# HGRN heads in groups of three instead of two, with shared scratch buffers

## The chip, the cores and the metric

The program runs on all 8 cores of one Trainium2 chip. Each core works on one prompt of 2048 tokens and on 16 samples of 8 tokens, with the same weights; the cores exchange nothing. The metric is the device time of one execution in microseconds, that of the slowest core.

## What is computed

One layer of a decoder trunk with a pooling mixer, an HGRN2 mixer and a gated feed-forward part. The change is in the HGRN2 mixer, which works head by head (8 heads of 128 channels) in chunks of 64 tokens:

```python
q = heads(jax.nn.silu(z_q)); f = lb + (1.0 - lb) * jax.nn.sigmoid(z_f)
k = heads(1.0 - f); logf = heads(jnp.log(f)); v = heads(z_i)
b = jnp.cumsum(logf, axis=2)                 # within a chunk
qd, kd, kt = q * jnp.exp(b), k * jnp.exp(-b), k * jnp.exp(b[:, :, -1:] - b)
att = jnp.where(causal, jnp.einsum('bnthk,bnshk->bnhts', qd, kd), 0.0)
o_intra = jnp.einsum('bnhts,bnshv->bnthv', att, v)
# over the chunks, one after another:
#   s = exp(b at the chunk's end) * s + kt^T v ;  o_inter = qd . s_before
o = o * lax.rsqrt(jnp.mean(jnp.square(o), axis=-1, keepdims=True) + RMS_EPS)
o = o.reshape(B, L, D_HGRN) * hgrn_norm_w * jax.nn.silu(z_og)
```

The heads are independent of each other; the chunks of a head are not.

## The kernel before

Activations stand transposed, channels on partitions and tokens along the free axis. A core takes its tokens in three passes: 768, 768, and 512 with the 128 sample tokens behind them. In each pass come the HGRN heads, the pooling mixer, the merge, the first layer norm, the feed-forward part and the second layer norm. The HGRN stage splits a pass into token groups of at most 512 columns: 512 and 256 in passes 0 and 1, 512 alone in pass 2.

`head_stream` (line 563) is one head on one token group, written as a generator. Its stages are: four projections on PE, of the forget gate f, of q, of the output gate and of v, each followed by an ACT operation; two ACT Identities that make the gate (in `rP`) and k (in `Fk`) from the tanh of f; one DVE scan per chunk into `P`, the running product of the gate; a reciprocal; the products `KD`, `KT` (on POOL) and `QD`; the masked attention `AM` out of PSUM bank 4; a transpose of `KT` into `KTT`; the state steps, one per chunk (eight for 512 columns, four for 256), each a DVE update on line 628 of the head's 128x128 state, an ACT copy of it and the kv matmul (`kv_mm`) of the step after next, in bank 6 or 7; the output matmuls into bank 5; an RMS norm in many small DVE operations; and a broadcast by matmul with the final products. The other matmuls rotate through banks 0 to 3. A wait is kept for each bank as a whole, not for parts of it.

`zip_run` (line 703) takes several such generators and advances each by one `yield` in turn, so that all heads of a round are in the same stage and their instructions alternate on each engine's queue. Every engine works its queue in order. A round here is one token group of one pair of heads: head sets `HS[0]` and `HS[1]` are their scratch buffers. In the last token group of pass 2 one more generator goes along, a chain of the pair's two sample streams on the set `SS`, one after the other; a sample stream has about as many yields as a main one, so the second of them starts about when the main heads end. Each sample stream loads a state of 1 MB, updates it and stores it.

Weights come in units of 1 MB in float32 (256 columns of `w_in`; a head needs two). `next_unit` (line 432) hands out the next one and keeps `lookahead` more on their way. In pass 0 `_load` brings a unit to one of two staging buffers, ACT casts it into one of the `WBF` ring's buffers, and a later transfer stores the cast unit in HBM; in passes 1 and 2 the cast unit of 512 KB is loaded from there into the ring. All transfers are issued by one queue, SP's, in the order of the program. A cast stands in ACT's queue where `next_unit` is called, ahead of the round's other work.

Helpers record all instructions, so a line of the profile is the helper's: L351, L353, L356, L359 and L377 are DVE operations (L356 also POOL), L363 and L365 ACT, L368 matmuls, L371 transposes, L374 scans, L394 reciprocals, L103 transfers.

Of the kernel before, what the change touches and what calls it, by code (L numbers as in the profile page):

```python
# [6 lines left out]
F32 = mybir.dt.float32  # L7
BF16 = mybir.dt.bfloat16
# [172 lines left out]
def build_nc():  # L181
# [29 lines left out]
    with es:  # L211
        K = Trk(nc)
        T = K.tok
        sb = lambda n, s, d=F32: es.enter_context(nc.sbuf_tensor(n, list(s), d))
        ARENA_F = 52000
        arena = sb("arena", [128, ARENA_F], F32)
        apos = [0]

        def carve_at(off, nel, dt):
            nb = nel * (2 if dt == BF16 else 4)  # L220
            assert off % 4 == 0
            a = arena[:, off // 4:(off + nb + 3) // 4]
            if dt == BF16:
                a = a.bitcast(BF16)[:, :nel]
            return a

        def carve(nel, dt):
            off = apos[0]
            nb = (nel * (2 if dt == BF16 else 4) + 63) // 64 * 64
            apos[0] += nb  # L230
            assert apos[0] <= ARENA_F * 4, "arena overflow"
            return carve_at(off, nel, dt)

        v3 = lambda a, n0: a.rearrange("p (a b) -> p a b", a=n0)
# [17 lines left out]
        def mk_set(wd, nt, nm):  # L252
            S_ = HSet()
            S_.Fa = carve(wd, F32); S_.tFa = T(nm + "Fa")
            S_.Fk = carve(wd, F32); S_.tFk = T(nm + "Fk")
            S_.P = carve(wd, F32); S_.tP = T(nm + "P")
            S_.rP = carve(wd, F32); S_.trP = T(nm + "rP")
            S_.Qs = carve(wd, F32); S_.tQs = T(nm + "Qs")
            S_.KD = carve(wd, BF16); S_.tKD = T(nm + "KD")
            S_.KT = carve(wd, BF16); S_.tKT = T(nm + "KT")  # L260
            S_.QD = carve(wd, BF16); S_.tQD = T(nm + "QD")
            S_.VT = v3(carve(wd, BF16), nt); S_.tVT = T(nm + "VT")
            S_.SG = carve(wd, F32); S_.tSG = T(nm + "SG")
            S_.AM = v3(carve(wd, BF16), nt); S_.tAM = T(nm + "AM")
            S_.KTT = v3(carve(wd, BF16), nt); S_.tKTT = T(nm + "KTT")
            S_.O32 = S_.rP; S_.tO32 = S_.trP
            S_.OSQ = S_.KT; S_.tOSQ = S_.tKT
            S_.BM = v3(S_.Qs, nt); S_.tBM = S_.tQs
            S_.tBM2 = T(nm + "BM2")
            S_.RSs = carve(16, F32); S_.tRSs = T(nm + "RSs")  # L270
            S_.toks = [S_.tFa, S_.tFk, S_.tP, S_.trP, S_.tQs, S_.tKD, S_.tKT, S_.tQD, S_.tVT, S_.tSG, S_.tAM, S_.tKTT, S_.tRSs]
            return S_

        HS = [mk_set(512, 4, "A"), mk_set(512, 4, "B")]
        SS = mk_set(128, 1, "S")
        for i_, S_ in enumerate(HS):
            S_.SBFC = v3(carve(9 * 128, BF16), 9); S_.tSBFC = T("SBFC%d" % i_)
# [3 lines left out]
        S0 = v3(carve(16 * 128, F32), 16); tS0 = T("S0")  # L281
        S0B = v3(carve(16 * 128, BF16), 16); tS0B = T("S0B")
        VEXP = v3(carve(16 * 128, BF16), 16); tVEXP = T("VEXP")
        hg_toks = HS[0].toks + HS[1].toks + SS.toks + [tS0, tS0B, tVEXP]
        rc_end = apos[0]
        apos[0] = rc_off
        ZP = carve(528, F32); tZP = T("ZP")
# [16 lines left out]
        rc_end = max(rc_end, apos[0])  # L304
        apos[0] = rc_end
        STG = [carve(2048, F32) for _ in range(2)]; tSTG = [T("STG%d" % i) for i in range(2)]
        WBF = [carve(2048, BF16) for _ in range(6)]; tWBF = [T("WBF%d" % i) for i in range(6)]
        CONS = carve(464, F32); tCONS = T("CONS")
        SMALL = carve(64, F32); tSMALL = T("SMALL")
        IDB = carve(128, BF16); ONESB = carve(128, BF16); tCB = T("CB")  # L310
# [24 lines left out]
        PS = [es.enter_context(nc.psum_tensor("PS%d" % i, [128, 512], F32)) for i in range(8)]  # L335
# [22 lines left out]
        def STT(out, in0, sc, in1, op0, op1, r=(), w=()):  # L358
            K.op("dve", lambda e: e.scalar_tensor_tensor(out=out, in0=in0, scalar=sc, in1=in1, op0=op0, op1=op1), r, w)  # L359

        def ACT(out, in_, func, r=(), w=(), scale=1.0, bias=None):
            if bias is None:
                K.op("act", lambda e: e.activation(out=out, in_=in_, func=func, scale=scale), r, w)  # L363
            else:
                K.op("act", lambda e: e.activation(out=out, in_=in_, func=func, scale=scale, bias=bias), r, w)  # L365

        def MM(out, lhsT, rhs, start, stop, r=(), w=()):
            K.op("pe", lambda e: e.matmul(out, lhsT=lhsT, rhs=rhs, start=start, stop=stop), r, w)  # L368
# [35 lines left out]
        def flush_spill():  # L404
            _, sid_, nel_, b_, bt_ = spill_q.pop(0)
            K.dma(d_scr[sid_][:, :nel_], b_[:, :nel_], bt_, False, w=[scr_tok[sid_]])

        def _load(ap, nel, sid=None, from_scr=False):
            i = wctr[0]
            wctr[0] += 1  # L410
            b, bt = WBF[i % 6], tWBF[i % 6]
            if from_scr:
                while spill_q:
                    flush_spill()
                K.dma(b[:, :nel], d_scr[sid][:, :nel], bt, True, r=[scr_tok[sid]])
                return b, bt
            j = sctr[0]
            sctr[0] += 1
            s_, st = STG[j % 2], tSTG[j % 2]
            K.dma(s_[:, :nel], ap, st, True)  # L420
            ACT(b[:, :nel], s_[:, :nel], AF.Copy, r=[st], w=[bt])
            if sid is not None:
                scr_tok[sid] = T("scr%d" % sid)
                spill_q.append((i, sid, nel, b, bt))
            while spill_q and i - spill_q[0][0] >= 2:
                flush_spill()
            return b, bt
# [4 lines left out]
        def next_unit(lookahead=2):  # L432
            while len(wloaded) < 1 + lookahead and wq:
                wloaded.append(_load(*wq.pop(0)))
            return wloaded.pop(0)
# [112 lines left out]
        for ps_ in range(NPASS):  # L548
            last = ps_ == NPASS - 1
            base, plen = PASSES[ps_]  # L550
# [12 lines left out]
            def head_stream(h, B, c0, n, is_s):  # L563
                qf, tqf, vo, tvo = units[h]
# [37 lines left out]
                if not is_s:  # L602
                    ACT(B.SBFC[:, 0, :], S32x[0][:, h, :], AF.Copy, r=[tS32h[0][h]], w=[B.tSBFC])
                    if KVMODE == "batch":
                        for c in range(nch):
                            ti, hf = c // 2, c % 2
                            bi = B.kvb[c // 4]
                            sl = PS[bi][:, (c % 4) * 128:(c % 4 + 1) * 128]
                            MM(sl, B.KTT[hf * 64:(hf + 1) * 64, ti, :], B.VT[hf * 64:(hf + 1) * 64, ti, :], True, True, r=[B.tKTT, B.tVT], w=[tPS[bi]])
                        yield  # L610
                    def kv_mm(c):
                        ti, hf = c // 2, c % 2
                        bi = 6 + c % 2
                        sl = PS[bi][:, (2 * B.sidx + (c // 2) % 2) * 128:(2 * B.sidx + (c // 2) % 2 + 1) * 128]
                        MM(sl, B.KTT[hf * 64:(hf + 1) * 64, ti, :], B.VT[hf * 64:(hf + 1) * 64, ti, :], True, True, r=[B.tKTT, B.tVT], w=[tPS[bi]])

                    if KVMODE != "batch":
                        kv_mm(0)
                        kv_mm(1)
                    for c in range(nch):  # L620
                        if KVMODE == "batch":
                            bi = B.kvb[c // 4]
                            sl = PS[bi][:, (c % 4) * 128:(c % 4 + 1) * 128]
                        else:
                            bi = 6 + c % 2
                            sl = PS[bi][:, (2 * B.sidx + (c // 2) % 2) * 128:(2 * B.sidx + (c // 2) % 2 + 1) * 128]
                        si, so = c % 2, (c + 1) % 2
                        STT(S32x[so][:, h, :], S32x[si][:, h, :], B.P[:, c * 64 + 63:c * 64 + 64], sl, ALU.mult, ALU.add,
                            r=[tS32h[si][h], B.tP, tPS[bi]], w=[tS32h[so][h]])
                        ACT(B.SBFC[:, c + 1, :], S32x[so][:, h, :], AF.Copy, r=[tS32h[so][h]], w=[B.tSBFC])  # L630
                        if KVMODE != "batch" and c + 2 < nch:
                            kv_mm(c + 2)
                        yield
                    po, tpo = pbank() if KVMODE == "batch" else (PS[5], tPS[5])
                    for ti in range(ntile):
                        MM(po[:, ti * 128:(ti + 1) * 128], B.VT[:, ti, :], B.AM[:, ti, :], True, False, r=[B.tVT, B.tAM], w=[tpo])
                        for hf in range(2):
                            c = 2 * ti + hf
# [53 lines left out]
                yield  # L692

            def get_units(h):
                qf_, tqf = next_unit()
                vo_, tvo = next_unit()
                units[h] = (v3(qf_, 8), tqf, v3(vo_, 8), tvo)

            def chain(*gs):
                for g_ in gs:  # L700
                    yield from g_
# [12 lines left out]
                        except StopIteration:  # L714
                            gens.remove(g_)

            for hp in range(4):
                h0, h1 = 2 * hp, 2 * hp + 1
                get_units(h0)
                get_units(h1)  # L720
                for ti_, (c0_, n_, _) in enumerate(ptgs):
                    gl = [head_stream(h0, HS[0], c0_, n_, False), head_stream(h1, HS[1], c0_, n_, False)]
                    if last and ti_ == len(ptgs) - 1:
                        gl.append(chain(head_stream(h0, SS, plen, 128, True), head_stream(h1, SS, plen, 128, True)))
                    zip_run(gl)
            if last:
                for h in range(8):
# [239 lines left out]
```

How the kernel before makes its waits and increments, by code:

```python
        def run(e, name):  # L140
            seen = {}
            for o in ops[name]:
                for d in o.deps:
                    if d[0] == "e":
                        sem, val, key = esem[d[1].eng], d[1].val, d[1].eng
                    else:
                        sem, val, key = d[1].dsem, d[2], id(d[1])
                    if seen.get(key, 0) >= val:
                        continue
                    e.wait_ge(sem, val)
                    seen[key] = val
                if o.fn is None:
                    continue
                ins = o.fn(e)
                if o.dtok is not None:
                    ins.then_inc(o.dtok.dsem, 16)
                elif o.inc:
                    ins.then_inc(esem[name], 1)
```

## Time and profile before

| | us |
|---|---|
| median of 2 runs | 2596.58 (2595.23 to 2597.92) |
| profiled execution, own time | 2587.95 |
| its span, slowest core (core 0) | 2586.4 |
| spans of the 8 cores | 2556.2 to 2586.4 |
| mean granted TensorE clock, core 0 | 0.738 of full speed |
| PE busy | 1392.4 (54%) |
| DVE busy | 1072.4 (41%) |
| ACT busy | 692.0 (27%) |
| POOL busy | 180.8 (7%) |
| transfers, share of 16 engines | 30.5% |

The busy shares are means over the whole span. The heads of a pass take the stretches from about 87 to 414 us, 981 to 1317 us and 1780 to 2147 us.

### The profile page before, as it was taken

How to read it: one execution, taken by the hardware profiler on the slowest of the kernel's cores; microseconds unless marked ns; L12 is line 12 of the kernel's file. 1: busy time of each engine (PE TensorE's matmuls, PEld its weight loads, DVE VectorE, ACT ScalarE, POOL GpSimd, SP SyncE). 2: the span in 40 equal slices, each digit the busy share in tenths (PEclk: the TensorE clock that was granted, in tenths of full speed). 3: DMA queues.
4: the chain of work that ended last, by engine and by line, in shares of the span. 5: the costliest groups of instructions: out<-in, count | busy, mean ns of one | idle time of the engine just before them, and what ended most of it. 6: DMA issues, size and time to landing. Idle time of an engine off the chain costs nothing.

```text
span 2586.4 us, 31064 instructions; the slowest of 8 cores (2556.2 to 2586.4 us)
## 1 busy us (share of the span) xinstructions
PE 1392.4 (54%) x9240; PEld 799.8 (31%) x9240; DVE 1072.4 (41%) x2663; ACT 692.0 (27%) x1180; POOL 180.8 (7%) x156
## 2 busy tenths in 40 slices
PE   0454452467279734553539649763344432672992
PEld 0232231234145412332315326432122221341551
DVE  1354653312522154546552432235565563225225
ACT  3344334333245222332312121012232221112101
POOL 0010110011000000001101000000211210010000
PEclk9666665688689866666669869886566565796996
DMA  7422025466268712000012302303221314330331
GB/s 223 145 98 71 28 82 195 133 206 200 80 219 278 247 51 77 33 33 33 5 37 87 118 29 102 97 34 114 62 69 66 98 34 46 73 127 31 115 107 41
DMA packets 102547, 253.73 MB, mean 98 GB/s; under 512 B 24176, under 2 KB 46960, under 8 KB 92144
## 3 DMA queue, kind: packets, MB, share of 16 engines
q1 hardware_dynamic: 102384, 251.75, 30.5%
q8 instruction: 78, 1.28, 0.2%
q14 instruction: 85, 0.70, 0.1%
HBM read 197.20 MB, written 54.52 MB: 97 GB/s over the span
## 4 chain that ended last, share of the span: by engine, by line
PE 38%; DVE 23%; DMA 13%; issue 13%; ACT 9%; POOL 2%; DVEq 1%; SPq 1%; ACTq 0%; POOLq 0%
PE PS L368 38%; DVE arena L356 11%; ACT arena L363 7%; DVE arena L359 4%; DVE arena L374 3%; DMA arena<-xT 3%; DMA arena<-wada 3%; DVE arena L353 2%; ACT arena L365 2%; DMA arena<-win 2%; POOL arena L356 2%; DMA arena<-wd 1%; DMA zps<-arena 1%; DVEq L150 1%; DMA arena<-wscr 1%
## 5 line engine op out<-in xcount | busy, mean ns | idle before, releaser
L368 PE MATMUL PS<-arena 128*128 128x512 bf16 (+5 forms) x9104 | 1375.1, 311 | 1167.0 <-ACT arena L363 413.8
L368 PEld LDWEIGHTS PS<-arena 128*128 128x128 bf16 x9104 | 788.4, 105 | 1752.4 <-issue 1378.2
L363 ACT ACTIVATE arena<-PS 128x512 f32<-128x512 f32 (+8 forms) x588 | 266.4, 470 | 1148.0 <-PE PS L368 835.7
L363 ACT ACTIVATE arena<-arena 128x128 bf16<-128x128 f32 (+5 forms) x431 | 337.1, 808 | 564.7 <-DVE arena L359 140.9
L356 DVE TENSOR_TENSOR arena<-arena 128x4 f32<-128x4 f32 (+15 forms) x713 | 329.7, 471 | 68.5 <-ACT arena L363 23.5
L356 POOL TENSOR_TENSOR arena<-arena 128x512 bf16<-128x512 f32 (+6 forms) x152 | 180.6, 1190 | 2115.8 <-DVE arena L356 1616.7
L356 DVE TENSOR_TENSOR arena<-arena,PS 128x512 bf16<-128x512 f32 (+1 forms) x212 | 117.7, 555 | 316.0 <-PE PS L368 221.8
L359 DVE SCALAR_TENSOR_TENSOR arena<-arena,PS 128x128 f32<-128x128 f32 (+2 forms) x352 | 129.1, 394 | 271.2 <-ACT arena L363 197.4
L374 DVE TENSOR_TENSOR_SCAN arena<-arena 128x64 f32<-128x64 f32 (+1 forms) x384 | 89.3, 254 | 235.9 <-ACT arena L365 213.1
L359 DVE SCALAR_TENSOR_TENSOR arena<-PS,arena 128x512 f32<-128x512 f32 x92 | 57.9, 629 | 188.9 <-PE PS L368 162.8
L365 ACT ACTIVATE arena<-arena 128x512 f32<-128x512 f32 (+4 forms) x136 | 89.7, 695 | 120.6 <-DVE arena L353 118.9
L394 DVE RECIPROCAL arena<-arena 128x512 f32<-128x512 f32 (+2 forms) x48 | 112.8, 2385 | 0.4
L353 DVE TENSOR_SCALAR arena<-arena 128x512 f32<-128x512 f32 (+11 forms) x183 | 72.8, 398 | 82.6 <-ACT arena L365 34.5
L359 DVE SCALAR_TENSOR_TENSOR arena<-arena 128x4 f32<-128x4 f32 (+6 forms) x252 | 83.6, 333 | 26.6 <-DVE arena L356 3.1
L351 DVE TENSOR_SCALAR arena<-PS 128x4 f32<-128x4 f32 (+5 forms) x60 | 13.7, 234 | 133.0 <-PE PS L368 133.0
L356 DVE TENSOR_TENSOR arena<-PS,arena 128x512 bf16<-128x512 f32 (+3 forms) x64 | 30.1, 470 | 23.6 <-PE PS L368 20.5
L351 DVE TENSOR_SCALAR arena<-PS,arena 128x17 f32<-128x17 f32 x48 | 11.3, 235 | 66.0 <-PE PS L368 62.3
L377 DVE COPY arena<-arena 128x16 f32<-128x16 f32 x40 | 7.0, 174 | 63.6 <-ACT arena L363 62.0
L351 DVE TENSOR_SCALAR arena<-arena 128x4 f32<-128x4 f32 (+11 forms) x137 | 27.5, 214 | 8.9 <-DVE arena L353 0.3
L371 PE MATMUL PS<-arena 128*128 128x128 bf16 x136 | 22.5, 299 | 10.9 <-POOL arena L356 10.9
L377 DVE CAST arena<-arena 128x4 bf16<-128x4 f32 (+4 forms) x50 | 21.6, 432 | 4.5 <-DMA arena<-consts 3.9
L363 ACT ACTIVATE arena<-PS,arena 128x512 bf16<-128x512 f32 (+2 forms) x24 | 13.5, 563 | 36.6 <-PE PS L368 35.5
(8 smaller groups left out, 17.6 us busy)
## 6 DMA issues: line engine op xcount, KB each, us to landing
arena<-wscr SPq DMA_DIRECT2D x112, 512.0 KB, 4.4
wscr<-arena SPq DMA_DIRECT2D x56, 512.0 KB, 9.0
arena<-win SPq DMA_DIRECT2D x26, 1024.0 KB, 8.1
arena<-wada SPq DMA_DIRECT2D x24, 1024.0 KB, 6.2
arena<-xT SPq DMA_DIRECT2D x32, 384.0 KB, 6.9
arena<-wg SPq DMA_DIRECT2D x11, 1024.0 KB, 7.8
arena<-wu SPq DMA_DIRECT2D x11, 1024.0 KB, 8.5
arena<-wd SPq DMA_DIRECT2D x16, 704.0 KB, 6.3
```

The lines of the kernel that those rows point to most:

```text
L150: e.wait_ge(sem, val)
L351: K.op(eng, lambda e: e.tensor_scalar(out=out, in0=in0, scalar1=s1, scalar2=None, op0=op0), r, w)
L353: K.op(eng, lambda e: e.tensor_scalar(out=out, in0=in0, scalar1=s1, scalar2=s2, op0=op0, op1=op1), r, w)
L356: K.op(eng, lambda e: e.tensor_tensor(out=out, in0=in0, in1=in1, op=op), r, w)
L359: K.op("dve", lambda e: e.scalar_tensor_tensor(out=out, in0=in0, scalar=sc, in1=in1, op0=op0, op1=op1), r, w)
L363: K.op("act", lambda e: e.activation(out=out, in_=in_, func=func, scale=scale), r, w)
L365: K.op("act", lambda e: e.activation(out=out, in_=in_, func=func, scale=scale, bias=bias), r, w)
L368: K.op("pe", lambda e: e.matmul(out, lhsT=lhsT, rhs=rhs, start=start, stop=stop), r, w)
L371: K.op("pe", lambda e: e.transpose(out=out, in_=in_, identity=IDB), r, w)
L374: K.op("dve", lambda e: e.tensor_tensor_scan(out=out, data0=d0, data1=d1, initial=1.0, op0=ALU.mult, op1=ALU.add), r, w)
L377: K.op(eng, lambda e: e.tensor_copy(out=out, in_=in_), r, w)
L394: K.op("dve", lambda e: e.reciprocal(out=out, in_=in_), r, w)
```

## The change

The heads are taken in groups of 3, 3 and 2 in place of four pairs. A third head set is added, and to make room four of a set's buffers are put on top of others: `P` on `Fa` (the tanh, read by the two Identities), `AM` on `Fk`, `KTT` on `KD`, and `SG` becomes bf16. The kv matmuls of a head use one slot of 128 columns in banks 6 and 7. The ring `WBF` has 7 buffers in place of 6, and inside the heads one unit is kept ahead in place of two. In pass 2 the samples of a group still form one chain, now of three.

```diff
-            S_.P = carve(wd, F32); S_.tP = T(nm + "P")
+            S_.P = S_.Fa; S_.tP = S_.tFa
...
-            S_.SG = carve(wd, F32); S_.tSG = T(nm + "SG")
-            S_.AM = v3(carve(wd, BF16), nt); S_.tAM = T(nm + "AM")
-            S_.KTT = v3(carve(wd, BF16), nt); S_.tKTT = T(nm + "KTT")
+            S_.SG = carve(wd, BF16); S_.tSG = T(nm + "SG")
+            S_.AM = v3(S_.Fk.bitcast(BF16)[:, :wd], nt); S_.tAM = S_.tFk
+            S_.KTT = v3(S_.KD, nt); S_.tKTT = S_.tKD
...
-        HS = [mk_set(512, 4, "A"), mk_set(512, 4, "B")]
+        HS = [mk_set(512, 4, "A"), mk_set(512, 4, "B"), mk_set(512, 4, "C")]
...
-        WBF = [carve(2048, BF16) for _ in range(6)]; tWBF = [T("WBF%d" % i) for i in range(6)]
+        WBF = [carve(2048, BF16) for _ in range(7)]; tWBF = [T("WBF%d" % i) for i in range(7)]
...
-            b, bt = WBF[i % 6], tWBF[i % 6]
+            b, bt = WBF[i % 7], tWBF[i % 7]
...
-                        sl = PS[bi][:, (2 * B.sidx + (c // 2) % 2) * 128:(2 * B.sidx + (c // 2) % 2 + 1) * 128]
+                        sl = PS[bi][:, B.sidx * 128:(B.sidx + 1) * 128]
...
             def get_units(h):
-                qf_, tqf = next_unit()
-                vo_, tvo = next_unit()
+                qf_, tqf = next_unit(1)
+                vo_, tvo = next_unit(1)
...
-            for hp in range(4):
-                h0, h1 = 2 * hp, 2 * hp + 1
-                get_units(h0)
-                get_units(h1)
+            for grp in ((0, 1, 2), (3, 4, 5), (6, 7)):
+                for h_ in grp:
+                    get_units(h_)
                 for ti_, (c0_, n_, _) in enumerate(ptgs):
-                    gl = [head_stream(h0, HS[0], c0_, n_, False), head_stream(h1, HS[1], c0_, n_, False)]
+                    gl = [head_stream(h_, HS[i_], c0_, n_, False) for i_, h_ in enumerate(grp)]
                     if last and ti_ == len(ptgs) - 1:
-                        gl.append(chain(head_stream(h0, SS, plen, 128, True), head_stream(h1, SS, plen, 128, True)))
+                        gl.append(chain(*[head_stream(h_, SS, plen, 128, True) for h_ in grp]))
                     zip_run(gl)
```

What this does to the order shows best on DVE at the state steps of the first round of pass 0. PS4 is the attention's bank, PS6 and PS7 are those of the kv matmuls; s_pe in the brackets is a wait for PE, s_act one for ACT, s_dve one for DVE itself. Before, with two heads:

```order
L356 TENSOR_TENSOR arena<-PS4,arena 128x512 [waits s_pe] x2
L359 SCALAR_TENSOR_TENSOR arena<-arena,PS6 128x128 [waits s_pe] x2
L359 SCALAR_TENSOR_TENSOR arena<-arena,PS7 128x128 [waits s_dve,s_pe,s_act] x2
L359 SCALAR_TENSOR_TENSOR arena<-arena,PS6 128x128 [waits s_dve]
L359 SCALAR_TENSOR_TENSOR arena<-arena,PS6 128x128 [waits s_dve,s_pe,s_act]
L359 SCALAR_TENSOR_TENSOR arena<-arena,PS7 128x128 [waits s_dve,s_act]
L359 SCALAR_TENSOR_TENSOR arena<-arena,PS7 128x128 [waits s_dve,s_pe,s_act]
```

The same place now, with three heads:

```order
L356 TENSOR_TENSOR arena<-PS4,arena 128x512 [waits s_pe,s_dve] x3
L359 SCALAR_TENSOR_TENSOR arena<-arena,PS6 128x128 [waits s_pe] x3
L359 SCALAR_TENSOR_TENSOR arena<-arena,PS7 128x128 [waits s_dve,s_pe,s_act] x3
L359 SCALAR_TENSOR_TENSOR arena<-arena,PS6 128x128 [waits s_dve]
L359 SCALAR_TENSOR_TENSOR arena<-arena,PS6 128x128 [waits s_dve,s_pe]
L359 SCALAR_TENSOR_TENSOR arena<-arena,PS6 128x128 [waits s_dve,s_pe,s_act]
L359 SCALAR_TENSOR_TENSOR arena<-arena,PS7 128x128 [waits s_dve,s_act]
L359 SCALAR_TENSOR_TENSOR arena<-arena,PS7 128x128 [waits s_dve,s_pe,s_act] x2
```

A step had one update with a wait for PE and one without; it now has two with and one without.

The second place is ACT in pass 0, from the end of one group's last round (256 columns) to the start of the next group's first round; the rows with 128x2048 are the casts of weight units. Before:

```order
L363 ACTIVATE arena<-PS 128x256 x5
L363 ACTIVATE arena<-arena 128x128 x10
L363 ACTIVATE arena<-PS 128x256 x4
L363 ACTIVATE arena<-arena 128x2048 x4
L363 ACTIVATE arena<-PS 128x512 x4
L365 ACTIVATE arena<-arena 128x512 x2
L363 ACTIVATE arena<-PS 128x512
```

And now, between the first and the second group:

```order
L363 ACTIVATE arena<-PS 128x256 x7
L363 ACTIVATE arena<-arena 128x128 x15
L363 ACTIVATE arena<-PS 128x256 x6
L363 ACTIVATE arena<-arena 128x2048 x6
L363 ACTIVATE arena<-PS 128x512 x6
L365 ACTIVATE arena<-arena 128x512 x2
L363 ACTIVATE arena<-PS 128x512
```

Six casts in place of four stand ahead of the round, and six evictions of f and q projections in place of four stand ahead of the first Identities.

## Rows read from the trace of the kernel before

**Rows 1.** The page, part 4: the chain that ended last, by engine.

```profile
PE 38%; DVE 23%; DMA 13%; issue 13%; ACT 9%; POOL 2%; DVEq 1%; SPq 1%; ACTq 0%; POOLq 0%
```

**Rows 2.** Stage windows: us, busy us (x instructions) of PE, PEld, DVE, ACT, POOL.

```profile
171.00:254.00 83.00, 39.25 (x297) 24.25 (x295) 46.15 (x136) 30.84 (x66) 8.52 (x8) 0.65 0.20 70
...
1866.00:1960.00 94.00, 39.20 (x296) 22.46 (x296) 54.03 (x162) 23.99 (x56) 16.36 (x10) 0.61 0.22 68
```

**Rows 3.** Timeline, a 512-column round of pass 1: start, us, engine, [idle before, releaser].

```profile
1070.39 0.60 ACT L363 ACTIVATE arena<-PS 128x512 f32<-128x512 f32 x1 [2.09 <-PE PS L368]
1072.18 0.60 ACT L363 ACTIVATE arena<-PS 128x512 f32<-128x512 f32 x1 [1.19 <-PE PS L368]
...
1074.40 1.51 ACT L365 ACTIVATE arena<-arena 128x512 f32<-128x512 f32 x2
1075.37 0.69 DVE L374 TENSOR_TENSOR_SCAN arena<-arena 128x64 f32<-128x64 f32 x2 [9.65 <-ACT arena L365]
...
1077.26 4.15 DVE L374 TENSOR_TENSOR_SCAN arena<-arena 128x64 f32<-128x64 f32 x14 [1.20 <-ACT arena L365]
...
1081.32 6.54 DVE L394 RECIPROCAL arena<-arena 128x512 f32<-128x512 f32 x2
1087.78 3.29 DVE L356 TENSOR_TENSOR arena<-arena 128x512 bf16<-128x512 f32 x4
...
1092.50 0.69 DVE L356 TENSOR_TENSOR arena<-PS,arena 128x512 bf16<-128x512 f32 x1 [0.84 <-PE PS L368]
```

**Rows 4.** Timeline, the same round: state updates on DVE.

```profile
1093.14 0.35 DVE L359 SCALAR_TENSOR_TENSOR arena<-arena,PS 128x128 f32<-128x128 f32 x1
...
1095.32 0.60 DVE L359 SCALAR_TENSOR_TENSOR arena<-arena,PS 128x128 f32<-128x128 f32 x2 [0.58 <-PE PS L368]
...
1096.51 0.60 DVE L359 SCALAR_TENSOR_TENSOR arena<-arena,PS 128x128 f32<-128x128 f32 x2 [0.58 <-ACT arena L363]
```

**Rows 5.** Timeline, the same round from the output matmuls to its end.

```profile
1103.20 1.09 ACT L363 ACTIVATE arena<-PS 128x512 bf16<-128x512 f32 x2 [0.94 <-PE PS L368]
...
1105.60 1.08 ACT L363 ACTIVATE arena<-PS 128x512 bf16<-128x512 f32 x2 [1.31 <-PE PS L368]
1105.71 0.16 DVE L351 TENSOR_SCALAR arena<-PS 128x4 f32<-128x4 f32 x1 [3.90 <-PE PS L368]
...
1114.02 0.96 DVE L356 TENSOR_TENSOR arena<-arena 128x4 f32<-128x4 f32 x2
...
1117.74 1.61 DVE L359 SCALAR_TENSOR_TENSOR arena<-arena 128x512 bf16<-128x512 f32 x2
```

**Rows 6.** Timeline, DVE alone, the 256-column round behind it.

```profile
1126.75 3.34 DVE L394 RECIPROCAL arena<-arena 128x256 f32<-128x256 f32 x2
1130.00 1.78 DVE L356 TENSOR_TENSOR arena<-arena 128x256 bf16<-128x256 f32 x4
...
1132.74 0.42 DVE L356 TENSOR_TENSOR arena<-PS,arena 128x256 bf16<-128x256 f32 x1 [0.63 <-PE PS L368]
...
1149.31 1.08 DVE L359 SCALAR_TENSOR_TENSOR arena<-arena 128x256 bf16<-128x256 f32 x2
```

**Rows 7.** Timeline, start of pass 0: the last casts of weight units on ACT.

```profile
80.33 1.91 ACT L363 ACTIVATE arena<-arena 128x2048 bf16<-128x2048 f32 x1 [3.77 <-DMA arena<-win]
...
84.89 1.91 ACT L363 ACTIVATE arena<-arena 128x2048 bf16<-128x2048 f32 x1 [2.66 <-DMA arena<-win]
```

**Rows 8.** Timeline, pass 2, second pair: ends of sample streams, loads of units (SPq).

```profile
1868.31 4.10 SPq L103 DMA_DIRECT2D arena<-wscr  x4
...
1872.36 19.05 PE L368 MATMUL PS<-arena 128*128 128x128 bf16 x146 [6.94 <-POOL arena L356]
...
1873.43 0.35 DVE L359 SCALAR_TENSOR_TENSOR arena<-arena 128x128 bf16<-128x128 f32 x1
...
1943.51 0.35 DVE L359 SCALAR_TENSOR_TENSOR arena<-arena 128x128 bf16<-128x128 f32 x1
...
1967.83 0.35 DVE L359 SCALAR_TENSOR_TENSOR arena<-arena 128x128 bf16<-128x128 f32 x1
```

More of the change, by code:

```diff
@@ L214, in build_nc @@
         sb = lambda n, s, d=F32: es.enter_context(nc.sbuf_tensor(n, list(s), d))
-        ARENA_F = 52000
+        ARENA_F = 53200
         arena = sb("arena", [128, ARENA_F], F32)
@@ L270, in mk_set @@
             S_.RSs = carve(16, F32); S_.tRSs = T(nm + "RSs")
-            S_.toks = [S_.tFa, S_.tFk, S_.tP, S_.trP, S_.tQs, S_.tKD, S_.tKT, S_.tQD, S_.tVT, S_.tSG, S_.tAM, S_.tKTT, S_.tRSs]
+            S_.toks = [S_.tFa, S_.tFk, S_.trP, S_.tQs, S_.tKD, S_.tKT, S_.tQD, S_.tVT, S_.tSG, S_.tRSs, S_.tBM2]
             return S_
-        HS = [mk_set(512, 4, "A"), mk_set(512, 4, "B")]
+        HS = [mk_set(512, 4, "A"), mk_set(512, 4, "B"), mk_set(512, 4, "C")]
         SS = mk_set(128, 1, "S")
@@ L283, in build_nc @@
         VEXP = v3(carve(16 * 128, BF16), 16); tVEXP = T("VEXP")
-        hg_toks = HS[0].toks + HS[1].toks + SS.toks + [tS0, tS0B, tVEXP]
+        hg_toks = HS[0].toks + HS[1].toks + HS[2].toks + SS.toks + [tS0, tS0B, tVEXP]
         rc_end = apos[0]
@@ L625, in head_stream @@
                             bi = 6 + c % 2
-                            sl = PS[bi][:, (2 * B.sidx + (c // 2) % 2) * 128:(2 * B.sidx + (c // 2) % 2 + 1) * 128]
+                            sl = PS[bi][:, B.sidx * 128:(B.sidx + 1) * 128]
                         si, so = c % 2, (c + 1) % 2
```

## Prediction

> **What bounds the kernel now.** I read the page's chain first: no engine owns it, PE has 38%, DVE 23%, and 13% each go to transfers and to time without a visible cause [rows 1]. So the stage that changes has to be read by itself. The HGRN stage runs in rounds of two heads. The stage windows show what a pair of rounds is made of [rows 2]: in 83 us of pass 0 PE is busy 39, DVE 46, ACT 31 us; in the last pass, with the sample streams, DVE is busy 54 of 94. Nothing is full, DVE is the fullest. The timeline of one round then shows why [rows 3 to 5]: all streams of a round stand in the same stage at the same time, so DVE waits for projections, runs scans, reciprocals and products without a gap, ping-pongs with PE over the state, waits for PE and ACT, and finishes with a long run of small operations. A round is one chain through these stages. The reader should look for two kinds of time in it: stages whose length is per head (a third head lengthens them by half), and waits that are per round (a third head gets them free). The change pays off only by the second kind.
>
> **A 512-column round, third head added.** The pair's round runs from 1075.37 - 9.65 = 1065.72 to 1117.74 + 1.61 = 1119.35, 53.6 us [rows 3, 5]. Step by step:
> - Projections. The first scan needs the first head's forget gate, which ACT computes behind the silu of the last head's q. Two more projections come ahead, at 1072.18 - 1070.39 = 1.79 each [rows 3]: +3.6. PE's slow first projections of a burst are paid once, as now.
> - The alias of P on Fa. A scan now overwrites what the second Identity still reads. Today the scan started 0.97 us into the two Identities of 1.51 us [rows 3]; it will wait for the second: +0.75. The other aliases (AM on Fk, KTT on KD, bf16 SG) wait for operations that are finished several steps earlier, inside the same round or long before the next; I cost them at nothing, and 0.5 us a round if that cover is gone.
> - Scans. The second head's scans begin 1.89 after the first head's; a third head starts another 1.89 later, then 20 scans at 4.15/14 = 0.30 remain in place of 14: +3.7.
> - Reciprocal 6.54/2 = +3.3; products 3.29/2 = +1.65 [rows 3]. Pure DVE time.
> - Masked attention. One PSUM bank serves all heads, so each further head costs a wait and the product, 0.84 + 0.69 [rows 3]: +1.5.
> - State steps. Now a step of two heads takes 1096.51 - 1095.32 = 1.19, two updates in a row and 0.58 of waiting for PE [rows 4]. The wait is per neighbour, not per round: the update of the second head reads a bank whose last write is the first head's kv matmul of the step after next, which waits for the first head's update. The new instruction order shows the same wait at the second and at the third head, none at the first. Two updates in a row last 0.60, one alone 0.35, so the second starts 0.25 behind the first, and from the start of an update to that of the head that waits for it are 1.19 - 0.25 = 0.94. Six of the eight steps have this wait (their kv matmul two steps on exists), two add only 0.25: 6 x 0.94 + 0.5 = +6.1. A third head is dearer here than each of the first two (1.19/2 = 0.6 a step).
> - Output. The one bank PS5 is evicted head by head, 1105.60 - 1103.20 = 2.4 apart [rows 5], of which some 0.3 is covered by the longer last steps: +2.1.
> - RMS norm. From 1105.71 to 1114.02 + 0.96 DVE works through both heads' small operations, 9.27 us [rows 5]; half of it: +4.6. They depend on each other in each head and run head after head, so nothing is filled up.
> - One more final product: +0.8.
>
> The sum is +28.1, against 26.8 for half a pair's round. The third head is not cheaper than the first two.
>
> On the banks: the wait of 0.84 at the attention product and those at the state steps [rows 3, 4] come from banks that all heads share. The Trainium skill (Perfetto Trace Analysis, Optimizing Tensor Performance, Matmuls) wants independent matmul groups rotated through different banks, so that one's eviction overlaps the next one's matmuls. The trace agrees with it; a kernel that followed it here would pay 0.7 in place of 1.5 and 2.4 in place of 6.1, and the sum above would be 23.6.
>
> **A 256-column round.** It takes 1149.31 + 1.08 - 1119.35 = 31.0 us [rows 5, 6]. The same list: reciprocal 1.67, products 0.89, attention 0.63 + 0.42, state steps 2 x 0.94 + 2 x 0.25 = 2.4, output 1.3, small operations some 4.2 (nearly as many ns each as at 512), and for projections, alias, scans and final product half of the 8.85 us above, 4.4: +15.9, against 15.5 for half the round.
>
> **Passes 0 and 1.** Four pairs of T = 53.6 + 31.0 = 84.7 become two groups of T + 44.0 and one pair of T + 1.3 (the alias): 3T + 89.3 in place of 4T, **+4.6 us** in each pass. As an estimate with its ends: a group could be 5 us better or worse, 10 us a pass, and half as much in the shorter rounds of pass 2.
>
> **Pass 2.** It has one 512 round per group, beside which the sample streams of the group's heads run one after another. With a sample beside it a pair's round takes from 1873.43 + 0.35 to 1943.51 + 0.35, 70.1 us, 16.5 more than without; a sample alone takes until 1967.83 + 0.35, 24.3 us [rows 8]. Only one sample per group has main heads beside it. Now four run hidden and four alone; afterwards three and five: 24.3 - 16.5 = +7.8. The main heads: 2 x 28.1 + 0.75 - 53.6 = +3.4. Together **+11.2**.
>
> **Weights.** Three heads hold six units and the ring has seven, so only one unit is ahead instead of two. In pass 0 each unit is a DMA and a cast on ACT, in order ahead of the round's tanh. The casts at the start come 84.89 - 80.33 = 4.6 apart [rows 7]; seven instead of six stand there: +4.6, and as the four PSUM banks are full by then, two projections come after that on a PE that has idled, some 3.1 each where I counted 1.79: +2.7. At the second group six casts stand where four stood; two are staged and take 3.8, four more come 4.6 apart, 22 us after ACT is free. The third head's longer tail, the broadcast and the first projection cover some 17 of it and the banks hold four projections: +2 (0 to 9). One unit fewer is cast ahead for the modulation matmuls after the heads, a stretch that runs at the pace of these units: +4.6. Sum **+13.9**. In passes 1 and 2 a unit is 512 KB without cast. In pass 1 its loads start as soon as the last projections of a group are done, most of a round early: nothing, save +1 at the pass's start, where the third head needs the fifth unit. In pass 2 they are issued behind the store of the last sample's state, four in 4.10 us just ahead of the new round's matmuls [rows 8]; the third head's first projection needs the fourth of six: +1.5 at two groups and +1 at the start, **+4**. The seventh buffer elsewhere: the loads stand in the same order behind the same ACT work, nothing.
>
> **Sum.** Pass 0: 4.6 + 13.9; pass 1: 4.6 + 1; pass 2: 11.2 + 4; together **+39 us**. The profiled execution took 2587.95 us (span 2586.4), so 2627 for one like it; the median of the runs is 8.6 us higher, 2596.58, and the measured time should be **2636 us**, 1.5% slower. A change under about 2%, 52 us, can't be told from none here: the bounds are 2545 and 2648.
>
> **Rivals.**
> - *The idle time is per round after all.* Then a third head costs only its DVE work: 46.15/2 = 23 of the 44 in a group [rows 2], and in the same share 14.7 of the 28.1 in a pass-2 round. Four groups save 21 each, two rounds 13.4 each, 111 us: 39 - 111 = -72, **2525**. For it: DVE is idle for 37 of 83 us [rows 2]. Against it: the waits that I can name are per head, and the order shows the wait at the state step twice. A rule of the Trainium skill (Perfetto Trace Analysis, Optimization Strategy) speaks for this case: stages with different limits may gain by being interleaved. Here the heads stand in the same stage, so the trace bears it out for the sample streams only, whose share gets smaller. Chance 0.09.
> - *The weight ring binds* (the other side of my forecast: slower by over 2%). With one unit ahead the second and third head's projections wait for units that are loaded at the group's start. If in passes 1 and 2 they come at pass 0's pace of 4.6 [rows 7], the fourth unit is some 8 us late in two groups of pass 2, the fifth some 10 at pass 1's start, and the second group of pass 0 pays 9 instead of 2: 13 + 9 + 7 = 29 more, **2665**. It decides from 13 us beyond my +39. For it: PE and ACT wait for nothing else at a pass's start; against: four loads went out in 4.10 us and the matmuls behind them ran on without a gap for 19 us [rows 8]. Chance 0.27, with the groups' upper ends in it.
>
> The forecast has 0.64. Range: downward the groups' end (4 x 5 + 2 x 3 = 26) and loads that all hide (18) give 2592; upward the weight ring's case and a little of the groups' end, 2668: **2592 to 2668**. The first rival and what lies beyond the ends are left out, 2 in 10. Faster 0.09, same 0.64, slower 0.27.
>
> **What would show it.** Right: a state step of some 2.1 us with two waits per step; three-head rounds of about 82 and 47 us; eight sample streams in pass 2 of which five stand alone; first tanh of pass 0 some 5 us later. Wrong: a three-head group below 120 us, which means that the stages of the heads drifted apart and filled each other's waits; or PE waiting for DMA at the start of groups, which is the weight ring.

## The result and the profile after

The kernel with groups of three takes 2640.37 us (median), the one before 2594.72 us, measured beside it: 45.7 us more, where +39 us and 2636 us were forecast. The ratio is 1.0191, 95% interval 1.016 to 1.0221, which is 1.9% slower or some 50 us. The profiled executions took 2641.88 us (span 2640.3) and 2587.95 us, 54 us apart. In some executions the cores of one die show a lower granted clock and the time is some per cent longer, so ratios leave these out, and of two kernels below that have few others (the earlier kv matmul with three heads, two lanes out of phase; medians of all executions 2593.03 and 2704.81) only the others are given.

The chain of the page, by engine, answers to [rows 1]: again no engine owns it.

```profile
PE 36%; DVE 24%; DMA 14%; issue 12%; ACT 10%; POOL 2%; DVEq 1%; SPq 1%; ACTq 0%; POOLq 0%
```

The next rows are DVE in the second group's 512-column round of pass 1, with the last row of the round before it and of the round behind it. They answer to [rows 3 to 6]: start, us, engine, in brackets the idle time before and who ended it.

```profile
1130.47 1.67 DVE L359 SCALAR_TENSOR_TENSOR arena<-arena 128x256 bf16<-128x256 f32 x3
1145.37 0.68 DVE L374 TENSOR_TENSOR_SCAN arena<-arena 128x64 f32<-128x64 f32 x2 [13.23 <-ACT arena L365]
...
1154.95 9.75 DVE L394 RECIPROCAL arena<-arena 128x512 f32<-128x512 f32 x3
1164.61 5.35 DVE L356 TENSOR_TENSOR arena<-arena 128x512 bf16<-128x512 f32 x6
...
1173.67 0.34 DVE L359 SCALAR_TENSOR_TENSOR arena<-arena,PS 128x128 f32<-128x128 f32 x1
...
1178.25 0.61 DVE L359 SCALAR_TENSOR_TENSOR arena<-arena,PS 128x128 f32<-128x128 f32 x2 [0.59 <-PE PS L368]
1179.37 0.35 DVE L359 SCALAR_TENSOR_TENSOR arena<-arena,PS 128x128 f32<-128x128 f32 x1 [0.52 <-PE PS L368]
1180.30 0.61 DVE L359 SCALAR_TENSOR_TENSOR arena<-arena,PS 128x128 f32<-128x128 f32 x2 [0.58 <-ACT arena L363]
...
1194.51 0.34 DVE L351 TENSOR_SCALAR arena<-PS 128x4 f32<-128x4 f32 x2 [5.93 <-PE PS L368]
...
1211.23 2.46 DVE L359 SCALAR_TENSOR_TENSOR arena<-arena 128x512 bf16<-128x512 f32 x3
...
1257.04 1.67 DVE L359 SCALAR_TENSOR_TENSOR arena<-arena 128x256 bf16<-128x256 f32 x3
```

The round runs from 1132.14 to 1213.69, **81.55 us** (81.7 forecast), the 256-column round behind it to 1258.71, **45.0** (46.9). Cut at the same operations as the pair's round [rows 3 to 5], the stages grew like this:

| stretch | pair | three | grown by | forecast |
|---|---|---|---|---|
| end of the last round to first scan (projections, alias) | 9.65 | 13.23 | 3.6 | 4.35 |
| scans | 5.95 | 9.58 | 3.6 | 3.7 |
| reciprocals | 6.46 | 9.66 | 3.2 | 3.3 |
| products and masked attention, to the first state update | 5.36 | 9.06 | 3.7 | 3.15 |
| state steps and output, to the first small operation | 12.57 | 20.84 | 8.3 | 8.2 |
| small operations, to the final product | 12.03 | 16.72 | 4.7 | 4.6 |
| final product | 1.61 | 2.46 | 0.85 | 0.8 |

The state step has two waits, one for each further head, and a step's period is 1180.30 - 1178.25 = 2.05 us here.

Pass 0 and the weight units, answering to [rows 7]: the last cast before the first tanh, then the first three casts and the last one at the second group's start, with the matmuls and the scan behind them.

```profile
90.05 1.91 ACT L363 ACTIVATE arena<-arena 128x2048 bf16<-128x2048 f32 x1 [4.39 <-DMA arena<-win]
91.87 2.04 ACT L363 ACTIVATE arena<-PS 128x512 f32<-128x512 f32 x4
...
199.23 3.71 ACT L363 ACTIVATE arena<-arena 128x2048 bf16<-128x2048 f32 x2
208.31 1.91 ACT L363 ACTIVATE arena<-arena 128x2048 bf16<-128x2048 f32 x1 [5.38 <-DMA arena<-win]
...
224.28 1.91 ACT L363 ACTIVATE arena<-arena 128x2048 bf16<-128x2048 f32 x1 [4.06 <-DMA arena<-win]
...
226.82 15.87 PE L368 MATMUL PS<-arena 128*128 128x512 bf16 x136 [5.58 <-ACT arena L363]
...
234.40 0.69 DVE L374 TENSOR_TENSOR_SCAN arena<-arena 128x64 f32<-128x64 f32 x2 [20.38 <-ACT arena L365]
```

ACT waits for the load. PE has four projections in its four banks and goes on when the first tanh, which stands behind the casts, has emptied one; DVE waits for both. DVE idles 20.38 us at this boundary where it idles 13.23 at the same place of pass 1, whose units need no cast.

Pass 2, second group, answering to [rows 8]: ends of sample streams and the group's loads.

```profile
1952.52 5.15 SPq L103 DMA_DIRECT2D arena<-wscr  x6
...
1957.64 0.35 DVE L359 SCALAR_TENSOR_TENSOR arena<-arena 128x128 bf16<-128x128 f32 x1
...
1961.27 1.89 PE L368 MATMUL PS<-arena 128*128 128x512 bf16 x8 [0.70 <-DMA arena<-wscr]
...
1963.80 19.39 PE L368 MATMUL PS<-arena 128*128 128x512 bf16 x184 [0.64 <-DMA arena<-wscr]
...
2059.74 0.35 DVE L359 SCALAR_TENSOR_TENSOR arena<-arena 128x128 bf16<-128x128 f32 x1
2084.69 0.35 DVE L359 SCALAR_TENSOR_TENSOR arena<-arena 128x128 bf16<-128x128 f32 x1
```

The group's round with its first sample takes 2060.09 - 1957.99 = 102.1 us, a sample alone 24.95. PE waits for weights only 0.70 and 0.64.

Between the stages stand memsets of one column on DVE, so the length of the heads' stage can be read off in every kernel. Here are those ahead of and behind pass 0's heads.

```profile
57.27 0.06 DVE L347 MEMSET arena<- 128x1 f32 x1
...
432.25 0.06 DVE L347 MEMSET arena<- 128x1 f32 x1 [0.20 <-DVE arena L359]
```

From before to after: pass 0 356.1 to 375.0, modulation and pooling behind it 94.1 to 100.6, pass 1 345.2 to 348.6, pass 2 383.6 to 409.1 us.

### The profile page after: what moved, and what is told of

It is laid out like the page before. It is cut to its first block, busy times and chain, and to the rows that moved or that the text cites. A ratio compares the mean times of both kernels' runs of the same rounds, so it can differ in the third digit from the quotient of the medians.

```text
span 2640.3 us, 31131 instructions; the slowest of 8 cores (2606.9 to 2640.3 us)
## 1 busy us (share of the span) xinstructions
PE 1394.8 (53%) x9240; PEld 799.5 (30%) x9240; DVE 1084.3 (41%) x2663; ACT 692.8 (26%) x1180; POOL 176.2 (7%) x156
## 4 chain that ended last, share of the span: by engine, by line
PE 36%; DVE 24%; DMA 14%; issue 12%; ACT 10%; POOL 2%; DVEq 1%; SPq 1%; ACTq 0%; POOLq 0%
PE PS L368 36%; DVE arena L356 12%; ACT arena L363 7%; DVE arena L359 5%; DMA arena<-win 3%; ACT arena L365 3%; DVE arena L374 3%; DMA arena<-wada 3%; DVE arena L353 2%; DMA arena<-xT 2%; DMA arena<-wd 2%; POOL arena L356 2%; DMA arena<-wscr 2%; DVEq L150 1%; DMA arena<-spT 1%
## 5 line engine op out<-in xcount | busy, mean ns | idle before, releaser
L368 PE MATMUL PS<-arena 128*128 128x512 bf16 (+6 forms) x9104 | 1377.8, 311 | 1221.2 <-ACT arena L363 415.6
L356 DVE TENSOR_TENSOR arena<-arena 128x4 f32<-128x4 f32 (+16 forms) x713 | 338.5, 483 | 75.9 <-ACT arena L363 30.4
L356 DVE TENSOR_TENSOR arena<-arena,PS 128x512 bf16<-128x512 f32 (+3 forms) x212 | 116.6, 555 | 314.4 <-PE PS L368 214.9
L363 ACT ACTIVATE arena<-PS,arena 128x512 bf16<-128x512 f32 (+2 forms) x24 | 13.5, 563 | 36.7 <-PE PS L368 35.3
```

The source lines that it names most:

```text
L356: K.op(eng, lambda e: e.tensor_tensor(out=out, in0=in0, in1=in1, op=op), r, w)
```

## Experiments

**Where the time lies.** The first run puts only pass 2 back into pairs, the second all passes, so that the aliases and the seven unit buffers remain; the third has only the alias of P, in the kernel before.

```diff
-            for grp in ((0, 1, 2), (3, 4, 5), (6, 7)):
+            for grp in (((0, 1), (2, 3), (4, 5), (6, 7)) if last else ((0, 1, 2), (3, 4, 5), (6, 7))):
```

> The changed kernel, with groups of three heads in passes 0 and 1 but pairs in pass 2; everything else as changed. Theory (the sum's way: in pass 2 the samples that run alone cost most, five instead of four): the heads' stage of pass 2 goes from 409 back to some 387 us (384 before, plus 3 for the alias), so 2640 - 22 = 2618. Rival (the ring: in pass 2 the units are loaded behind the last sample's store with only one ahead): one unit stays ahead, so the stage stays above 395 and the time above 2627.

Measured 2619.14 us, ratio to before 1.01 (1.0073 to 1.0128): theory. By the memsets the heads' stage of pass 2 takes 389.6 us.

```diff
+            for grp in ((0, 1), (2, 3), (4, 5), (6, 7)):
```

> The changed kernel with pairs in all passes: the aliases, the bf16 gate, the ring of seven with one unit ahead and the third (idle) head set remain. Theory: the three heads themselves cost most of it; what remains is the alias, 8 x 1.3 + 4 x 0.75 = 13 us, and some 3 for the ring, so 2595 + 16 = 2611. Rival (the ring binds, or the aliases do): it stays above 2625.

Measured 2606.83, ratio 1.0046 (1.0031 to 1.006): near the theory, not the rival.

```diff
+                S_.P = S_.Fa; S_.tP = S_.tFa
```

> The kernel before with P put on Fa and nothing else. Theory: the first scan of a round waits for the second Identity, 0.75 us in a 512 and 0.54 in a 256 round, 8 of each and 4 more in pass 2: 2595 + 13 = 2608; with the 2607 of all that remains when the third head is taken out, that leaves nothing for the ring with pairs. Rival (the scans queue behind each other anyway, and the ring of seven with one unit ahead costs the 10 us): 2595 to 2598.

Measured 2610.41, ratio 1.0061 (1.0041 to 1.008): theory. The differences of the ratios, times 2595: three heads in pass 2 cost 24 us, in passes 0 and 1 together 14, and what stays with pairs 12 (by the intervals uncertain by some 11, 8 and 4), together the 50 of the ratio. The alias of P alone gives 16 (11 to 21), so it covers that remainder. One unit ahead in place of two adds nothing to the sum when two heads use it, but it moves time: beside the run with the alias alone pass 0's heads take 357.1 in place of 363.3 us, the modulation and pooling behind them 101.4 in place of 95.1.

**Is the wait at the state step one of the bank and paid per head?** The kv matmul of a step is issued before the update of the step ahead of it, and so writes the bank that no head's update reads in this turn. In groups of three and in pairs:

```diff
                         kv_mm(0)
-                        kv_mm(1)
...
+                        if KVMODE != "batch" and c + 1 < nch:
+                            kv_mm(c + 1)
                         si, so = c % 2, (c + 1) % 2
...
-                        if KVMODE != "batch" and c + 2 < nch:
-                            kv_mm(c + 2)
```

> The changed kernel with the kv matmul of a step issued one step earlier in the program (ahead of the update of the step before it, in place of behind the update two steps before), so that no head's update reads a bank that its neighbour has just had written. Theory (the neighbour's wait of 0.94 us per further head is what makes the state steps long): a step of three heads falls from 2.1 to some 1.1 us, 4.9 us less in a 512 round and 1.0 in a 256 round of three, 2.8 in the two rounds of a pair: 14.6 in each of passes 0 and 1, 12 in pass 2, together 41, so 2599. Rival (the wait is for ACT's copy of the state, as the profile names ACT in half of the rows): no change, 2640.

The two executions that count took 2570.03 and 2576.53 us, too few for an interval.

> The kernel before with the same earlier kv matmul. Theory: a step of two heads falls from 1.19 to some 0.85 us, 2.1 us less in a 512 round and 0.7 in a 256 round: 11 us in each of passes 0 and 1, 8.4 in pass 2, so 2595 - 31 = 2564. Rival (ACT's copy): no change, 2595. Between this and the run with three heads: if the earlier kv gains more with three heads than with two, the shared bank's wait is per head.

Measured 2560.8, ratio 0.9878 (0.9825 to 0.9931). DVE of the first run, from the first state update to the first small operation:

```profile
1142.59 0.34 DVE L359 SCALAR_TENSOR_TENSOR arena<-arena,PS 128x128 f32<-128x128 f32 x1
1143.44 0.35 DVE L359 SCALAR_TENSOR_TENSOR arena<-arena,PS 128x128 f32<-128x128 f32 x1 [0.51 <-PE PS L368]
1144.31 6.13 DVE L359 SCALAR_TENSOR_TENSOR arena<-arena,PS 128x128 f32<-128x128 f32 x22 [0.52 <-PE PS L368]
1156.36 0.34 DVE L351 TENSOR_SCALAR arena<-PS 128x4 f32<-128x4 f32 x2 [5.93 <-PE PS L368]
```

Of 24 updates 22 run without a gap, 0.28 us each, where in the kernel after two of three waited 0.5 to 0.6. The stretch takes 1156.36 - 1142.59 = 13.8 us, 20.84 in the kernel after. The edit gives three heads some 66 us and pairs 34 (from 2594.72). With three heads that is more than the theory's 41, since a step falls to 3 x 0.28 = 0.84 us and not to 1.1. The memsets agree: the heads' stages of the three passes are 21.9, 20.5 and 25.7 us shorter with three heads, 12.4, 16.5 and 11.5 with pairs. So the wait belongs to the neighbour, as the prediction had it. With pairs this one moved call beats the kernel before. Three heads without the wait (2570 and 2577) still don't beat pairs without it (2560.8), so the wait is not all that keeps the third head from paying; part of that difference is the alias.

**Is it the lockstep that leaves a third head without gain?** Passes 0 and 1 run in lanes: each head set takes its next head as soon as it has finished one, and a lane starts some turns late (a turn is one step of every lane; a head has 28 + 22 = 50). Pass 2 runs in pairs. Two lanes use the buffers of the kernel before and are 12 turns apart, three lanes those of the kernel after, 17 apart:

```diff
+            def lane(i_, heads):
+                for h_ in heads:
+                    get_units(h_)
+                    for (c0_, n_, _) in ptgs:
+                        yield from head_stream(h_, HS[i_], c0_, n_, False)
...
+            if not last:
+                zip_run([late(17 * i_, lane(i_, range(i_, 8, 3))) for i_ in range(3)])
```

> The kernel before; in passes 0 and 1 each head set runs its own chain of heads and token groups without a common end of a round, and the second set starts 12 yields behind the first, so that the two heads of the chip's attention stand in different stages. Pass 2 as before. Theory (a round is one chain because all its heads stand in the same stage): the waits are filled by the other head's work, a pair's two rounds fall from 84.7 us towards DVE's busy 46, say 62 to 70, 4 pairs in 2 passes: 2595 - 150, 2410 to 2480. Rival (the queues are worked in order, so a head's wait blocks its neighbour's work too, and nothing is filled): above 2560.

The theory fell: the one execution that counts took 2626.86 us, more than the kernel before. A state update in one lane, and what stands ahead of it in ACT's queue:

```profile
1102.79 0.35 DVE L359 SCALAR_TENSOR_TENSOR arena<-arena,PS 128x128 f32<-128x128 f32 x1 [0.24 <-DVE arena L359]
...
1105.63 0.60 ACT L363 ACTIVATE arena<-PS 128x512 f32<-128x512 f32 x1 [3.58 <-PE PS L368]
1106.12 0.30 ACT L363 ACTIVATE arena<-arena 128x128 bf16<-128x128 f32 x1
1106.52 0.35 DVE L359 SCALAR_TENSOR_TENSOR arena<-arena,PS 128x128 f32<-128x128 f32 x1 [3.38 <-ACT arena L363]
```

The update at 1106.52 overwrites the state that the copy of 1106.12 reads, so it comes behind that copy. The copy stands on ACT behind the other lane's tanh, which waits 3.58 us for its projection. Here the waits are not filled but passed from lane to lane, since each engine takes its instructions in the order written. No other offset was tried with two lanes.

> The changed kernel's buffers and ring; in passes 0 and 1 three chains (heads 0, 3, 6; 1, 4, 7; 2, 5), each 17 yields behind the one before; pass 2 in pairs. Theory (the third head pays only where the heads stand in different stages): faster than two chains out of phase, DVE's 46 us a pair nearly reached, 50 to 58: 2350 to 2420. Rival (shared banks and in-order queues): not below the run with two chains.

Measured 2511.27, ratio **0.9682** (0.9659 to 0.9705). The direction was right, the size was not.

Three runs ask what did it. One has the same three lanes without an offset (0 for 17), one an offset of 9.

> The same three lanes as in the run three out of phase, but all starting together, so without the offset and still without a common start of each group. Theory (it is the offset that fills the waits): one turn through the three lanes costs what it costs in the changed kernel, 375.0/150 = 2.50 us in pass 0 and 348.6/150 = 2.32 in pass 1, over 150 turns, against 309.7/167 = 1.85 and 299.2/167 = 1.79 out of phase: 65 + 49 more than 2511, some 2626 (2605 to 2635). Rival (what helped was that no group waits for its slowest head, or the weights' loads are spread): stays at 2490 to 2520.

Measured 2625.58, ratio 1.0084 (1.0062 to 1.0106): theory. Removing the groups' common start gains next to nothing (1.01 with groups of three in passes 0 and 1); the offset does it.

> Three lanes with offsets of 9 and 18 turns in place of 17 and 34, so 159 turns a pass in place of 167. Theory (a turn costs 1.8 us as soon as the eight state steps of one lane no longer stand beside those of another, which 9 turns do): 8 turns of 1.82 less in each of two passes, 29 us: 2482 (2470 to 2495). Rival (the turn's cost depends on how far the lanes are apart, 2.4 us in step and 1.82 at a third of a head's 50 turns): about halfway, 2.1 a turn, 334 a pass, some 2570; above 2511 in any case.

Measured 2533.53, ratio 0.9713 (0.9676 to 0.975): neither. The interval overlaps that of offset 17; the turn costs 1.94 us, between the two.

The lengths of the heads' stage, from the memsets, over the number of turns:

| kernel | turns | pass 0, us | per turn | pass 1, us | per turn |
|---|---|---|---|---|---|
| before, pairs in step | 200 | 356.1 | 1.78 | 345.2 | 1.73 |
| two lanes, offset 12 | 212 | 366.3 | 1.73 | 359.6 | 1.70 |
| after, groups of three in step | 150 | 375.0 | 2.50 | 348.6 | 2.32 |
| three lanes, offset 0 | 150 | 371.6 | 2.48 | 346.3 | 2.31 |
| three lanes, offset 9 | 159 | 308.3 | 1.94 | 308.5 | 1.94 |
| three lanes, offset 17 | 167 | 309.7 | 1.85 | 299.2 | 1.79 |

A third lane in step lengthens the turn by about as much as it saves in turns. Out of phase a turn takes 1.7 to 1.85 us with two lanes 12 apart or three 17 apart, though it carries 400/212 = 1.9 heads on average with two and 400/167 = 2.4 with three (8 heads of 50 turns). So the third lane is nearly free, and the second gains nothing by its offset of 12. The windows show the same; 200 us of pass 1 in the kernel after, then with three lanes 17 apart (columns as in [rows 2], then granted clock, DMA share, GB/s):

```profile
1000.00:1200.00 200.00, 94.54 (x708) 56.70 (x708) 103.70 (x289) 61.09 (x150) 16.65 (x15) 0.65 0.10 36
```

```profile
1000.00:1200.00 200.00, 115.92 (x876) 69.26 (x876) 136.43 (x422) 73.03 (x194) 25.23 (x24) 0.70 0.09 31
```

**Both findings together.** First two lanes with the earlier kv matmul, then three:

> The two chains out of phase, and the kv matmul one step earlier. Theory: in pass 2 it gains what it gained with two heads in phase, some 8 us; in passes 0 and 1 two heads are seldom in the state steps together, so each waits for its own kv matmul only, and little is left to gain, 0 to 10 us: 8 to 18 us below the run without it. Rival: it gains as much as in phase, 34 us.

Measured 2598.45, ratio 1.0004 (0.9975 to 1.0034), some 29 below the one execution of the two lanes without it, nearer to the rival. The memsets show 6.4 and 3.6 of it in passes 0 and 1 (366.3 to 359.9, 359.6 to 356.0), where pairs in step gained 12.4 and 16.5; that is nearer to the theory. So this run doesn't settle how much of the wait was hidden.

> Three lanes out of phase, and the kv matmul issued one step earlier. Theory (the bank wait at the state steps is paid per head whatever stands beside it): the two lanes out of phase gained some 29 us by this edit, of which pass 2 is about 8; three lanes out of phase run through as many heads, so some 28 below the three lanes' 2511: 2483 (2470 to 2495). Rival (with three lanes out of phase something else is last at each step, so the bank wait is hidden): only pass 2 gains, 2503.

Measured 2478.12, ratio **0.9513** (0.9495 to 0.953), near the theory: below three lanes without it by 33 us by the medians, by 44 by the ratios (the kernel before took 2603.88 us beside this run and 2595.26 beside that one). The stage takes 297.0, 285.7 and 378.2 us in the three passes, 12.7, 13.5 and 9.1 less. This version beats both kernels, by 4.9% and more.

## Why the prediction was right

*The 512-column round.* Forecast 81.7, measured 81.55, and no stage of the table is off by more than 0.8 us. The kv experiment confirms the reason for the largest term, a wait that each further head pays at the bank: without it three heads gain more than pairs do.

*The 256-column round.* Forecast 46.9, measured 45.0. I halved the terms of the longer round where I had no rows. That put 2.2 us more on the wait before the first scan, which grew by 5.13 - 4.39 = 0.7. The two groups of pass 1 are 3.8 us better by the whole round, more than the gap between its measured 3.4 and the 5.6 forecast (4.6 + 1).

*The alias of P.* Forecast 0.75 for a 512 round, 1.3 for both rounds of a pair: 8 x 1.3 in passes 0 and 1 and 4 x 0.75 in pass 2, 13 us with pairs throughout; alone it measured 16 (11 to 21), by the memsets 7.2, 7.6 and 7.1 in the three passes where 5.2, 5.2 and 3 were forecast. One part was left out: `mk_set` puts the alias on the sample set `SS`, too. With the alias alone a sample by itself takes 24.5 to 24.9 us, before 23.8 to 24.3.

*Weights in pass 0.* The start is right: the first tanh comes at 91.87 instead of 86.71 us, 5.2 later (4.6 forecast for the cast), and DVE idles 43.34 us ahead of its first scan in place of 31.57, 11.8 more, against 4.6 + 2.7 + 3.6 + 0.75 = 11.7; no run shows the 2.7 for a PE that has idled by itself. The second group's boundary was sized at 2 (0 to 9) and shows 20.38 - 13.23 = 7 us. The cover was sized right, the casts were not: they end 224.28 + 1.91 - 199.23 = 27 us after ACT is free, not 22, since the first that wasn't staged starts only 9.1 us after it and the next ones 4.9 to 6.0 apart, not 4.6. Of these 27 some 20 are covered, as forecast (22 - 2). The modulation stretch grew by 6.5 (4.6). In all the heads' stage of pass 0 grew by 18.8, against 4.6 + 13.9 - 4.6 = 13.9.

*Pass 2.* This is the mis-sized term: 11.2 + 4 forecast, the stage grew by 25.4. The structure was right: five samples alone, three with main heads. But I took a sample beside main heads at the pair's 16.5; beside three heads it costs 102.1 - 81.55 = 20.5 (the round alone taken from pass 1), 4 more in each of two groups; why, no run shows. A sample alone takes 24.95 (forecast 24.3) in the stretch shown, where the alias on the sample set stands. Regrouping into pairs takes 409.1 - 389.6 = 19.5 us off the stage; the 6 that stay above the kernel before are about what the alias alone adds there (7.1). The loads were not the cause: PE's two waits for them, 1.3 us together, are within the 1.5 forecast.

*The rivals.* That idle time is per round (2525) fell with the table: every stage grew with the head. It comes true under a condition I had only put under "wrong": heads in different stages. The rule of the Trainium skill (Perfetto Trace Analysis, Optimization Strategy) that interleaving stages with different limits may help is borne out by three lanes 17 turns apart (2511). Three in step (2626) interleave nothing of that kind, and two lanes 12 apart, which do, gained nothing (2627). The weight ring as the bound (2665) is seen in pass 0 only: its 9 at the second boundary was nearly reached, while in pass 2 PE waited 0.70 and 0.64 us where 8 was the price, and at pass 1's start, where 10 was the price, the first scan's wait grew by 24.29 - 18.97 = 5.3, the 3.6 + 0.75 + 1 of the forecast.

So sign and size held. Stage by stage the profiled pair gives 39 + 10 (pass 2) + 7 (pass 0: 5 in the heads' stage, 2 in the modulation) - 2 (pass 1) = 54; the medians, +45.7, lie between that and the forecast. That they come within 7 us of it is in part luck: by the profiles the sum is 15 us short, 10 of them in pass 2.

## What to carry to other kernels

Before adding a stream to a round, cut the round at fixed operations and ask of each stage whether its length is per stream; where all streams stand in the same stage nearly all of it is, idle time too. Apart from the wait at the bank, the idle time was had here only by setting the streams apart, and two heads, 12 turns apart, were not enough: in their trace a copy stood on ACT behind the other head's wait, since engines take their instructions in the order written. A wait for a bank that several streams share is paid once per neighbour; look first whether the writer can be issued a step earlier.

## What was not expected of the hardware

Of TensorE's clock: in 200 us of pass 1 the mean granted clock is 0.65 with groups of three in step and 0.70 with three lanes 17 apart, with PE busy 94.54 and 115.92 us. It moves between 1.2 and 2.4 GHz, so filling the waits also gave the engine more time at the upper level. The mean matmul hardly changed, 94.54/708 = 0.134 against 115.92/876 = 0.132 us over all shapes (0.428 against 0.412 for those of 512 columns), so how much of the 2511 comes from the clock is left open.
